# A ninth preloaded expert slot, filler transposes before three TensorE gaps, and a reordered first row gather

## The edit

The scratch for DMA descriptors at the start of every partition shrinks from 16 KB to 2 KB, and all buffers move down by 14 KB. The place freed, with 2 KB at the end of the split buffer, becomes "third" (16 KB per partition), into which slot 2 of expert 1 is loaded right behind ahead0. Ring slot 3 for expert 1 is then loaded alone, where slots 2 and 3 were loaded together. TensorE gets transposes of the identity that nobody reads: 11 ahead of the first turning of x, 10 behind it, 24 between the turned logits and the ranking. The last logit matmuls wait for their inputs in two steps. The first gather reads x in x's own order and ScalarE's copy does the reordering. Row half 1 of the output is stored in two pieces where it was four.

```diff
--- before.py
+++ after.py
@@ -120,7 +120,7 @@
 
 
 def build_program(nc, i_, consts, wa, wb_, out):
-    ring_at = 16512
+    ring_at = 2176
     ts = nc.alloc_sbuf_tensor_at
     K = 1024
 
@@ -132,8 +132,9 @@
     hr = at("hr", [P, 2, KT, T], HR_AT, F32R)
     WR_AT = HR_AT + 32 * K
     wr = at("wr", [P, 3, 2, 1024], WR_AT, F32R)
-    XR = WR_AT + 24 * K
+    XR = WR_AT + 38 * K
     MX = XR + 16 * K
+    third = at("third", [P, 4096], WR_AT + 22 * K)
     OV = ring_at + 48 * K
 
     x_sb = at("x_sb", [P, TT, D], XR)
@@ -684,11 +685,18 @@
 
     def r_logit_pe(pe, c):
         pe.wait_ge(S("router_in"), 80)
-        pe.wait_ge(S("r_hi"), V("r_hi") + 4 * c + 4)
+        pe.wait_ge(S("r_hi"), V("r_hi") + 4 * c + (4 if c < 3 else 2))
         for kt in range(4 * c, 4 * c + 4):
+            if kt == KT - 2:
+                pe.wait_ge(S("r_hi"), V("r_hi") + KT)
             mm = pe.matmul(px[3][0:NROUTE, 0:T], wro[:, kt, :], h2t[:, kt, :], start=kt == 0, stop=kt == KT - 1)
         if c == 3:
             mm.then_inc(S("r_logit"), 1)
+
+    def stay_busy(pe, n):
+
+        for _ in range(n):
+            pe.transpose(pj[1][:, 0:P], C("ident"), C("ident"))
 
     def rows_pe(pe):
         pe.wait_ge(S("ident_in"), 16)
@@ -1558,6 +1566,7 @@
 
         sp.wait_ge(S("unit_done"), 2 * NU)
         expert_slot(1, 0, ahead[0], "ahead0")
+        expert_slot(1, 2, third, "ahead2")
         sp.wait_ge(S("r_logit"), V("r_logit") + 1)
         expert_slot(1, 1, ahead[1], "ahead1")
 
@@ -1574,7 +1583,9 @@
         for s_ in range(2):
             sp.wait_ge(S(f"used{s_}"), 1)
             expert_slot(2, s_)
-        expert(1, 1, (1, 2))
+        sp.wait_ge(S("used3"), 1)
+        expert_slot(1, 3)
+        expert(1, 1, (2,))
         expert(2, 2, (1, 2))
         with sp.Fori(3, NE) as e:
             expert(e, e)
@@ -1588,11 +1599,10 @@
 
         sp.wait_ge(S("summed"), (nov + NE) * 8 + 5)
         sp.dma_start(ov[:, 0, :], x_sb[:, 0, :]).then_inc(S("out_done"), 16)
-        for c in range(4):
-            if c:
-                sp.wait_ge(S("summed"), (nov + NE) * 8 + (5 + c))
-            sp.dma_start(ov[:, 1, c * 512:(c + 1) * 512], x_sb[:, 1, c * 512:(c + 1) * 512]).then_inc(S("out_done"), 16)
-        sp.wait_ge(S("out_done"), 80)
+        for c in range(2):
+            sp.wait_ge(S("summed"), (nov + NE) * 8 + (6 + 2 * c))
+            sp.dma_start(ov[:, 1, c * 1024:(c + 1) * 1024], x_sb[:, 1, c * 1024:(c + 1) * 1024]).then_inc(S("out_done"), 16)
+        sp.wait_ge(S("out_done"), 48)
         sp.wait_ge(S("gates_out0"), 16 * 6)
         sp.wait_ge(S("gates_out1"), 16 * 6)
 
@@ -1633,7 +1643,9 @@
 
             act.wait_ge(S("x_chosen"), n + 1)
             act.activation(xg[:], pj[0][:, 0:512], ACT.Copy).then_inc(S("x_rows"), 1)
-        chosen_rows(0)
+        act.wait_ge(S("x_chosen"), 1)
+        act.activation(xg[:].rearrange("p (j q) -> p j q", j=4), pj[0][:, 0:512].rearrange("p (q j) -> p j q", j=4),
+                       ACT.Copy).then_inc(S("x_rows"), 1)
 
         def item_act(n):
             chosen_rows(n + 1)
@@ -1655,8 +1667,10 @@
     @block.tensor
     def _(pe):
         rows_pe(pe)
+        stay_busy(pe, 11)
         pe.wait_ge(S("x_cols0"), 16)
         turn_pe(pe, x_sb, "h", (0, 1))
+        stay_busy(pe, 10)
         for u in range(NU):
             for fn, a in sched["pe"].get(u, ()):
                 if fn is m_turn_pe:
@@ -1677,6 +1691,7 @@
             mm = pe.transpose(px[0][:, tt * 64:tt * 64 + NROUTE], ltb[0:NROUTE, tt * P:(tt + 1) * P], C("ident")[0:NROUTE, 0:NROUTE])
         mm.then_inc(S("r_lturned"), 1)
 
+        stay_busy(pe, 24)
         pe.wait_ge(S("r_onehot"), V("r_onehot") + 1)
         e01 = e12[:].rearrange("p a e -> p (a e)")
         pe.matmul(px[2][:, 0:2 * NE], before_r[:], e01, start=True, stop=False, skip_group_check=True)
@@ -1701,7 +1716,7 @@
             for tt in range(TT):
                 for c in range(4):
                     mm = pe.matmul(pj[0][c * 32:(c + 1) * 32, 0:512], oh[:, tt, :],
-                                   x_sb[:, tt, c // 2 * 1024:(c // 2 + 1) * 1024].rearrange("p (q j) -> p j q", j=8)[:, c % 2 * 4:c % 2 * 4 + 4, :],
+                                   x_sb[:, tt, c // 2 * 1024:(c // 2 + 1) * 1024].rearrange("p (q j) -> p q j", j=8)[:, :, c % 2 * 4:c % 2 * 4 + 4],
                                    start=tt == 0, stop=tt == TT - 1)
             mm.then_inc(S("x_chosen"), 1)
 
@@ -1726,14 +1741,14 @@
 
             for s_ in range(4):
                 w = RING[:, s_, :]
-                if peeled == 1 and s_ < 2:
-                    w = ahead[s_][:]
+                if peeled == 1 and s_ < 3:
+                    w = (ahead + [third])[s_][:]
                     pe.wait_ge(S(f"ahead{s_}"), 16)
                 elif s_ == 0 and peeled == 0:
                     pe.wait_ge(S("first_pair"), 32)
                 elif s_ == 0:
                     pe.wait_ge(S("pair0"), n * 16)
-                elif s_ == 2:
+                elif s_ == (3 if peeled == 1 else 2):
                     pe.wait_ge(S("pair1"), (n + 2) * 16)
                 for j in range(4):
                     for c in range(4):
@@ -1932,7 +1947,7 @@
     import concourse.bacc as bacc
     from concourse.bass_utils import run_bass_kernel_spmd
 
-    nc = bacc.Bacc("TRN2", target_bir_lowering=False, num_devices=1)
+    nc = bacc.Bacc("TRN2", target_bir_lowering=False, num_devices=1, dynamic_dma_scratch_size=2048)
     arrays, aps = {}, {}
     for name in _INS:
         a = np.ascontiguousarray(inputs[name])
```

## What the kernel has to compute

```python
grp_w, grp_idx = lax.top_k(softmax(xt @ w_grp + b_grp), 1)
top_w, top_idx = lax.top_k(softmax(exp_logits_of_that_group), TOP_K)     # TOP_K = 2
combine = zeros((N, N_EXPERTS)).at[token, expert_id].add(grp_w * top_w)
for g in range(N_GROUPS):                                                 # 4 groups of 8 experts
    gu = einsum('nd,edf->nef', xt, w_gate_up[sl])
    gate, up = split(gu, 2, axis=-1)
    act = silu(gate) * up * combine[:, sl, None]
    y = y + einsum('nef,efd->nd', act, w_down[sl])
```

## Baseline

| quantity | value |
|---|---|
| time, median of 3 runs | 1694.63 us (1693.49 to 1696.18) |
| profiled execution | 1694.4 us, its span 1692.6 us |
| PE busy | 1358.8 us (80%) |
| VectorE, ScalarE, GpSimd busy | 586.7, 509.3, 604.8 us |
| DMA | 546.81 MB, mean 323 GB/s over the span |
| chain that ended last | PE 51%, DMA 41%, VectorE 4% |
| 755 to 1693 us: PE busy, DMA share, rate | 620.33 us, 0.97, 418 GB/s |
| 100 to 700 us: PE busy, DMA share, rate | 592.96 us, 0.56, 195 GB/s |

### Its profile

One profiled execution on the slowest core, in us unless ns is written; L12 is line 12 of the kernel. 1 busy time (PEld: TensorE's weight loads), 2 busy tenths in 40 slices (PEclk: granted clock), 3 DMA queues, 4 the chain that ended last, 5 costly groups with the idle time before them and its releaser, 6 DMA issues.

```text
span 1692.6 us, 26157 instructions
## 1 busy us (share of the span) xinstructions
PE 1358.8 (80%) x10701; PEld 881.2 (52%) x10701; DVE 586.7 (35%) x1090; ACT 509.3 (30%) x832; POOL 604.8 (36%) x468
## 2 busy tenths in 40 slices
PE   7999999999999999997776666667575666666675
PEld 7998887888887788863322222222222222222222
DVE  1461334457647533115323131222323231322222
ACT  5543554543463466443111110101011110101010
POOL 5876976687897898850000000000000000000000
PEclk9999999999999999998989887888889897888887
DMA  9844554544455499857999999999999999999996
GB/s 323 232 151 150 199 175 162 174 162 149 149 190 186 133 313 314 339 204 335 421 434 433 432 433 429 431 432 434 433 432 431 431 431 432 434 433 432 431 431 255
DMA packets 98133, 546.81 MB, mean 323 GB/s; under 512 B 20068, under 2 KB 22680, under 8 KB 84632
## 3 DMA queue, kind: packets, MB, share of 16 engines
q1 hardware_dynamic: 97816, 545.93, 80.2%
q10 hardware_dynamic: 256, 0.03, 0.0%
HBM read 537.53 MB, written 8.39 MB: 323 GB/s over the span
## 4 chain that ended last, share of the span: by engine, by line
PE 51%; DMA 41%; DVE 4%; issue 1%; ACT 1%; POOL 1%; SPq 0%; DVEq 0%; ACTq 0%
DMA ring<-in_w_gate_up 41%; PE pj L490 25%; PE px L1741 11%; PE pj L498 8%; PE px L1215 1%; POOL wr L454 1%; DVE st L1229 1%; DVE zb L1181 1%; PE px L1008 1%; PE pj L1762 1%; DVE wbuf L1150 1%; PE px L938 1%; PE px L640 1%; PE px L811 0%; ACT wbuf L1165 0%
## 5 line engine op out<-in xcount | busy, mean ns | idle before, releaser
L454 POOL TENSOR_TENSOR wr<-ring,wr 128x512 fp32r<-128x512 f32 (+1 forms) x458 | 601.0, 1338 | 141.5 <-ACT wr L449 136.0
L1741 PE MATMUL px<-ring,xt 128*32 128x256 f32 x4032 | 305.4, 465 | 219.5 <-DMA ring<-in_w_gate_up 208.8
L490 PE MATMUL pj<-wr,hr 128*128 128x512 f32 x1920 | 452.8, 393 | 0.8 <-issue 0.6
L490 PEld LDWEIGHTS pj<-wr,hr 128*128 128x128 f32 x1920 | 355.9, 188 | 77.9 <-issue 3.9
L449 ACT ACTIVATE wr<-ring 128x512 fp32r<-128x512 f32 (+1 forms) x464 | 278.1, 621 | 231.5 <-PE pj L490 166.0
L1741 PEld LDWEIGHTS px<-ring,xt 128*32 128x32 f32 x4032 | 143.9, 129 | 390.4 <-DMA ring<-in_w_gate_up 257.8
L1635 ACT ACTIVATE xg<-pj 128x512 f32<-128x512 f32 x33 | 19.7, 597 | 611.4 <-PE pj L1694 610.1
L1762 PE MATMUL pj<-ring,act_t 128*32 128x512 f32 x1024 | 143.6, 712 | 51.0 <-DVE act_t L1912 49.2
L1920 DVE TENSOR_TENSOR x_sb<-x_sb,px 128x512 f32<-128x512 f32 x128 | 84.7, 683 | 178.7 <-PE px L1719 178.7
L498 PE MATMUL pj<-hr,wr 128*128 128x256 f32 x1104 | 139.3, 287 | 4.1 <-POOL wr L454 2.7
L1906 DVE COPY gu<-px 128x256 f32<-128x256 f32 x32 | 13.6, 425 | 369.8 <-PE px L1741 369.8
(11 more groups left out here) (341 smaller groups left out, 973.0 us busy)
## 6 DMA issues: line engine op xcount, KB each, us to landing
ring<-in_w_gate_up SPq DMA_DIRECT2D x60, 4096.0 KB, 23.6
ring<-in_w_down SPq DMA_DIRECT2D x31, 4096.0 KB, 23.5
ring<-in_w_in SPq DMA_DIRECT2D x41, 2048.0 KB, 7.5
ring<-in_w_out SPq DMA_DIRECT2D x8, 2048.0 KB, 9.3
ring<-in_w_gate_up SPq DMA_DIRECT2D x6, 2048.0 KB, 7.8
ring<-in_w_branch SPq DMA_DIRECT2D x8, 1024.0 KB, 7.0
gsb<-gates_d SPq DMA_DIRECT2D x12, 512.0 KB, 7.0
ring<-in_w_branch SPq DMA_DIRECT2D x8, 512.0 KB, 6.8
```

The costliest lines, as they stand in the source:

```text
L454: e.tensor_tensor(half(lo), src, half(hi).bitcast(F32), ALU.subtract).then_inc(S(done), 1)
L490: mm = pe.matmul(bank[:, tt * 512:(tt + 1) * 512], a_(ah, tt), wu[wh], start=first and n == 0, stop=last and n == 2)
L1741: mm = pe.matmul(px[1][c * 32:(c + 1) * 32, 0:256], xt[:, j, s_ * 32:(s_ + 1) * 32], cols[:, :, c % 2 * 2:c % 2 * 2 + 2], start=s_ == 0 an ...
```

## Expected

From the router on, DMA of expert weights was taken to bound the kernel, so only idle DMA time could be won. 6.2 - 0.5 + 2.0 + 0.2 = 7.9 us gave 1686.7 us, range 1683.5 to 1690 us.

## On the chip

New time over old: 0.9949, so faster.

The changed kernel takes 1687.02 us (median of 5 runs, 1683.84 to 1689.28) where the kernel before took 1694.63 us beside it (median of 5 runs, 1692.22 to 1696.65). The ratio is 0.9949 with a 95% interval of 0.9935 to 0.9963, so 8.6 us less by the ratio, 7.6 us by the medians. The profiled execution took 1687.02 us, its span is 1685.2 us.

What follows compares the result with a forecast made beforehand.

Steps and rivals of the forecast that it cites:

- The expert stage is bound by DMA, and only a pause of the DMA engines can be won: From the router to the end: 2 MB loaded in a hole of about 9 us gains 4.9 us at 430 GB/s.
- The pause also ends 1.3 us sooner, as fillers keep the clock at full speed: At the router's first gather (3.88 us): fillers halve it, logits come 0.6 us sooner, ScalarE's copy limits the gain to 1.3 us.
- About 0.5 us is lost where the ring waits for expert 1's matmuls: In the expert stage: the ring, filled further ahead, waits for expert 1's matmuls and gives back about 0.5 us.
- A warm start gives 2.0 us: At the start: first unit takes 5.00 us, the equal second 3.11 us; a warm TensorE moves everything behind it, 2.0 us.
- The three stores give 0.2 us: At the output's end: three stores carry the same 2 MB, counted as a gain of 0.2 us.
- The smaller scratch costs nothing: DMA descriptor scratch: no cost in the sum; otherwise transfers 1.3% slower over 920 us, 12 us more (slower by over 0.2%: 0.03).

## Afterwards

### Why the prediction was right in the total, and which steps missed

The forecast was 1686.7 us and the kernel takes 1687.02 us. The main cause of the gain is the ninth preloaded slot, 2 MB of expert 1's weights that are now loaded while the DMA engines would stand idle. Put alone into the kernel before, with the smaller scratch and the moved buffers that make room for it, it gave 4.4 us (ratio 0.9974, 0.9965 to 0.9984); with it alone taken out of the changed kernel the ratio rose from 0.9949 to 0.9972, 3.9 us. That is about half of the gain. The rest is a sum of small terms, of which one did not come, and of two effects that the forecast did not have: how fast the last expert's matmuls ran, and a trickle of packets at the very end. That the total fits to 0.3 us is therefore partly luck. The total itself is not firm either: the changed kernel with two more output stores had a ratio of 0.9971 in another session, 4.9 us and not 8.6 us ahead of the kernel before.

- **The expert stage is bound by DMA, and only a pause of the DMA engines can be won.** Right. Before and after, the queue moves 432 GB/s through the middle of the stage, and the pause before the load of ring slot 0 shrank from 8.6 to 4.4 us. From that load to the last sum, the six traces with the ninth slot have 905.9 us in the mean, the two without it 911.2 us. The 5.3 us between them are not all the slot's: the last expert's 32 down matmuls, behind the last wait for a transfer, took 5.34 us in both traces without the slot and in one of the six with it, and 3.64 us in the other five. Up to the second half of the last expert's gate/up matmuls, which still waits for its weights, the traces without the slot took 888.0 and 889.0 us and those with it 883.3 to 885.8 us: 3.9 us in the mean, where 4.9 us less 0.5 us were forecast. Whether the change has a part in the faster down matmuls at the end is not shown.
- **The pause also ends 1.3 us sooner, as fillers keep the clock at full speed.** This step failed in the profiled execution: the load of ring slot 0 came 19.62 us after the last projection matmul, where it was 19.59 us. Its first half was right: the router's logits began 0.60 us sooner, the gather fell from 3.88 to 1.92 us, ScalarE's program order set the limit, and the gate/up matmuls of expert 0 began 16.30 us after the last projection matmul in place of 17.49 us. What the sum left out is the idle time that it had itself worked out: TensorE then waits 2.33 us for ScalarE, with a granted clock of 0.74 from 768 to 772 us, and the next 128 matmuls took 9.08 us instead of 7.53 us. The slow stretch was moved, from work that ScalarE hides to work that the load waits for. With the 24 fillers ahead of the ranking left out, the gather was slow (3.56 us), those matmuls were fast (7.51 us), and the load came after 18.73 us. But the fillers do not force the bad case: in the changed kernel with two more output stores, which has the same fillers, the gather was slow too (3.52 us), the matmuls fast (7.46 us), and the load came after 18.38 us, 1.2 us sooner than before and about what was forecast. With the 24 fillers kept and those at the start left out, the three numbers were 1.92, 10.17 and 19.98 us. The times show no gain from the 24 fillers either: without them the ratio was 0.9946. The two-step wait for the logits' inputs and the new order of the gather were not tried alone. The Trainium skill, "TensorE: Matmul & The Clock Gate", section "What's actually happening", has the slow clock as the default state that activity lifts and idle time brings back; the fall of the granted clock behind the 2.33 us of waiting agrees with that.
- **About 0.5 us is lost where the ring waits for expert 1's matmuls.** A loss of about that size came, but at another place: 336 GB/s from 788 to 792 us are short of 430 by 0.9 us of transfer, and the load in question waited for the down matmuls of expert 0, which took 5.34 us at a granted clock of 0.62 from 784 to 788 us. With the ninth slot alone these matmuls took 3.64 us and the same stretch had 467 GB/s. A dip behind the wait for expert 1's matmuls is there as well (365 GB/s from 800 to 804 us), but the kernel before has one too (328 GB/s from 804 to 808 us).
- **A warm start gives 2.0 us.** Right in mechanism, somewhat too large: the first unit went from 5.00 to 3.11 us, and the last projection matmul ended 1.62 us sooner; over three traces each way it is 1.4 us. In two further traces with the same start, 2.3 us were lost again at about 490 us, so that over all five with it the mean is 0.5 us.
- **The three stores give 0.2 us.** The trace showed 1.20 us, but the stores are not what most of it comes from. The kernel before ends with a trickle of packets at some 26 GB/s behind the stores' burst, and so do two other traces, one with five stores and one with three. Five stores without the trickle took 5.40 us from the last sum to the end, three took 5.12 to 5.18 us. Some 0.25 us belong to the count, the rest to the trickle.
- **The smaller scratch costs nothing.** Right: 545.93 MB on the same hardware queue before and after, at 432 GB/s. The Trainium skill, "SBUF — State Buffer", section "SBUF size: 192, 224, or 256?", calls this scratch the ring of descriptors that are generated in software; the queue here is not one of those, and the trace agrees that its rate does not hang on it.

The sum as it was measured in the two profiled executions is 1.62 (start) + 4.58 (last projection matmul to last sum) + 1.20 (end) = 7.4 us, where 2.0 + 5.7 + 0.2 = 7.9 us was forecast. Of the 7.4 us, 1.70 us come from the last expert's down matmuls and some 0.9 us from the trickle; without these two, which differ from trace to trace, 4.8 us would be left.

### What to carry to other kernels

In a stage that streams weights at the full rate, look for the moments in which nothing is in the queue; memory that lets one more transfer start there is worth its bytes divided by the rate, and a trace of the DMA share tells beforehand how much of the pause is left to fill. Dummy work that keeps TensorE's clock up has to reach up to the work that counts: where another engine still holds TensorE back behind it, the slow stretch may only move, perhaps to a worse place, so ask which matmuls will be slow instead. When several small changes come together, a total that fits is no proof of its terms, and one trace each way is no proof of a term whose matmuls run slow in one execution and fast in the next: look first at how that term differs between traces that share its code.

### What the runs showed of the hardware that was not expected

**One VectorE instruction took 6.33 us in place of 0.43 us.** The code of the mixer stage is the same in the changed kernel and in the variant without the 24 fillers ahead of the ranking, yet the latter's last projection matmul ended 2 us later. GpSimd (POOL) and VectorE (DVE), first in the changed kernel, then in that variant:

```profile
478.31 9.58 POOL L455 TENSOR_TENSOR wr<-ring,wr 128x512 fp32r<-128x512 f32 x7
...
481.92 0.43 DVE L1114 TENSOR_SCALAR wbuf<-wbuf 128x512 f32<-128x512 f32 x1
```

```profile
478.08 8.78 POOL L455 TENSOR_TENSOR wr<-ring,wr 128x512 fp32r<-128x512 f32 x7
...
481.70 6.33 DVE L1114 TENSOR_SCALAR wbuf<-wbuf 128x512 f32<-128x512 f32 x1
...
495.79 4.51 PE L491 MATMUL pj<-wr,hr 128*128 128x512 f32 x18 [1.40 <-ACT wr L450]
```

ScalarE, in program order, stands behind that result and splits the next weights late, and TensorE waits: its busy time from 480 to 530 us is 47.18 us where it is 49.52 us in the changed kernel. The variant with 18 more fillers behind the gather shows the same (6.34 us); the six other traces show 0.43 us. That GpSimd holds VectorE up is a guess that was not tried: its subtractions run back to back beside this instruction in all eight traces, and in the six fast ones VectorE is not held up. What differs is that the seven took 8.78 us in the two slow traces, against 9.58 us in the changed kernel. The Trainium skill, "SBUF — State Buffer", section "Who interferes with whom", says that the two engines share a pair of ports as an exclusive lock, that a `tensor_scalar` in a two-port mode needs it, and that whoever issues first blocks the other wholly. A VectorE that waits while GpSimd keeps its speed would fit that, but why it happens in two traces of eight stays open. It costs 2.3 us, more than the start fillers gain.

**The clock after the same fillers is not the same.** Behind the same 24 transposes the gather took 1.92 us in two traces and 3.15 to 3.54 us in three, and the gate/up matmuls of expert 0 took 7.46 to 10.17 us in the five; the two together took 11.0 to 12.8 us in all eight. The Trainium skill, "TensorE: Matmul & The Clock Gate", section "What's actually happening", says that the number of slow matmuls varies from run to run of one kernel; the traces of the changed kernel and of the same kernel with two more output stores, which run the same code up to the end (gather 1.92 and 3.52 us), agree. A listed clock needs care too: from 12 to 16 us the kernel before is listed at 1.00, while its 24 matmuls took 5.00 us and the next 24 took 3.11 us.
